# The router on rows without their norm's root, expert 0's rows by 0/1 multiplications, and the ranks inside expert 0

**Profiler page.** How to read it: one execution, slowest core, us unless ns; L and a number is a source line. 1 busy time by engine, 2 the same in 40 slices (tenths; PEclk the granted TensorE clock), 3 DMA queues, 4 the chain that set the end, 5 groups by cost and what they waited for, 6 DMA issues and landing times.

```text
span 1606.7 us, 21436 instructions
## 1 busy us (share of the span) xinstructions
PE 1374.6 (86%) x8287; PEld 731.9 (46%) x8287; DVE 423.8 (26%) x808; ACT 286.8 (18%) x505; POOL 292.6 (18%) x291
## 2 busy tenths in 40 slices
PE   4798977787899668999999989999999999976565
PEld 2356753353699634443444434344443434433222
DVE  2257245543113342121100212021121212111233
ACT  1213444334244110111000101001011100000001
POOL 1337523231177020101011010101101000101000
PEclk9799988898999768999999999999998999988677
DMA  9676887685654727999999999999999999999993
GB/s 332 260 269 228 318 286 280 249 311 210 238 182 138 284 92 260 426 422 427 425 423 425 424 423 413 426 399 423 425 410 422 391 426 406 425 425 422 423 413 149
DMA packets 93257, 551.62 MB, mean 343 GB/s; under 512 B 12571, under 2 KB 12679, under 8 KB 56706
## 3 DMA queue, kind: packets, MB, share of 16 engines
q1 hardware_dynamic: 73936, 492.20, 75.9%
q0 software_dynamic: 17648, 50.30, 8.5%
q10 hardware_dynamic: 1570, 7.73, 1.3%
HBM read 540.35 MB, written 17.83 MB: 347 GB/s over the span
## 4 chain that ended last, share of the span: by engine, by line
PE 57%; DMA 30%; DVE 6%; ACT 3%; issue 2%; POOL 1%; ACTq 0%; SPq 0%; POOLq 0%; DVEq 0%
PE PS L1663 51%; DMA wide<-in_w_down 14%; DMA wide<-in_w_gu 9%; PE PS L1841 4%; DMA ring<-in_w_in 3%; DMA arena<-choice_rows 1%; DMA arena<-in_x_sample 1%; POOL WL L646 1%; DMA ring<-in_cache_sb_v 1%; DMA ring<-in_w_ada 1%; PE PS L2040 1%; PE PS L2021 0%; PE PS L1817 0%; ACT WL L801 0%; DVE arena L1540 0%
## 5 line engine op out<-in xcount | busy, mean ns | idle before, releaser
L1663 PE MATMUL PS<-wide,arena 128*32 128x256 f32 (+2 forms) x4416 | 789.2, 516 | 88.1 <-DMA wide<-in_w_gu 49.5
L1663 PEld LDWEIGHTS PS<-wide,arena 128*32 128x32 f32 (+2 forms) x4416 | 321.8, 143 | 528.8 <-issue 385.2
L646 POOL TENSOR_TENSOR WL<-ring,WL 128x1024 fp32r<-128x1024 f32 x48 | 119.3, 2498 | 129.7 <-ACT WL L801 129.6
L716 POOL DMA_INDIRECT choice_rows<-arena,rows_of x28 | 28.7, 1026 | 592.5 <-ACT arena L1067 374.0
L1663 PE MATMUL PS<-WH,WL 128*128 128x288 f32 x768 | 105.8, 298 | 7.9 <-POOL WL L646 3.2
L1663 PEld LDWEIGHTS PS<-WH,WL 128*128 128x128 f32 x768 | 103.9, 190 | 11.7 <-issue 5.1
L801 ACT ACTIVATE WL<-ring 128x1024 fp32r<-128x1024 f32 x56 | 58.2, 1055 | 148.1 <-DMA ring<-in_w_in 91.9
L1663 PE MATMUL PS<-WL,WH 128*128 128x512 f32 (+1 forms) x288 | 72.9, 414 | 10.5 <-DVE WH L1204 5.5
L1546 DVE TENSOR_SCALAR arena<-PS 128x256 f32<-128x256 f32 (+1 forms) x23 | 12.2, 529 | 260.4 <-PE PS L1663 260.1
L1075 ACT ACTIVATE arena<-arena 128x256 f32<-128x256 f32 (+1 forms) x23 | 11.5, 500 | 381.1 <-DVEq L1547 381.1
L1663 PE MATMUL PS<-ring,arena 128*32 128x512 f32 x256 | 63.2, 670 | 16.9 <-DMA ring<-in_cache_sb_v 14.0
(11 more groups left out here) (280 smaller groups left out, 1145.7 us busy)
## 6 DMA issues: line engine op xcount, KB each, us to landing
wide<-in_w_gu SPq DMA_DIRECT2D x128, 2048.0 KB, 21.5
wide<-in_w_down SPq DMA_DIRECT2D x128, 1024.0 KB, 25.4
ring<-in_w_ada SPq DMA_DIRECT2D x24, 1024.0 KB, 6.8
ring<-in_w_in SPq DMA_DIRECT2D x20, 1024.0 KB, 8.1
ring<-in_cache_sb_k SPq DMA_DIRECT2D x32, 256.0 KB, 4.5
ring<-in_cache_sb_k POOLq DMA_DIRECT2D x32, 256.0 KB, 5.3
ring<-in_cache_sb_v SPq DMA_DIRECT2D x32, 256.0 KB, 4.1
ring<-in_cache_sb_v POOLq DMA_DIRECT2D x32, 256.0 KB, 4.9
```

The lines of the kernel that those rows point to most:

```text
L646: pool.tensor_tensor(low, raw_half(h), high.bitcast(F32), ALU.subtract).then_inc(mix_low, 1)
L716: pool.indirect_dma_start((Y4 if isinstance(it, int) else Y4_late).rearrange("t (h n) -> (t h) n", h=n), bass.IndirectOffsetOnAxis(ap=rows ...
L1663: return T.matmul(out, lhsT, rhs, start=start, stop=stop, skip_group_check=True)
```

**Old kernel.**

| what | before |
|---|---|
| time, median of 3 runs (lowest to highest) | 1611.82 us (1611.12 to 1613.33) |
| span of the profiled execution | 1606.7 us |
| TensorE busy, share of the span | 1374.6 us, 86% |
| VectorE, ScalarE, GpSimd busy | 423.8, 286.8, 292.6 us |
| mean granted clock of TensorE | 0.906 of full speed |
| moved between memory and the core | 551.62 MB, mean 343 GB/s |
| chain of work that ended last | TensorE 57%, DMA 30%, VectorE 6% |

**Reference program.**

```python
def rms_norm(x, g):
    return x * lax.rsqrt(jnp.mean(x * x, axis=-1, keepdims=True) + NORM_EPS) * g

x  = x + ga1 * merge_branches(...)                      # residual rows after attention
h2 = rms_norm(x, g_norm2) * (1.0 + sc2) + sh2           # sc2, sh2: one row per sequence
logits = h2 @ w_router + b_router                       # (288, 32)
top_logit, top_e = lax.top_k(logits, 4)
gate = jax.nn.softmax(top_logit, axis=-1)
# each expert e takes the rows of h2 that chose it:
gu = rows @ w_gu[e] + b_gu[e]                           # (n, 2048)
g, u = jnp.split(gu, 2, axis=-1)
g, u = jnp.minimum(g, 7.0), jnp.clip(u, -7.0, 7.0)
y  = ((u + 1.0) * g * jax.nn.sigmoid(1.702 * g)) @ w_down[e] + b_down[e]
x  = x + ga2 * (sum over the token's four experts of gate * y)
```

**Change tried.** The router's product is taken on `x * gain` without the norm's root and without the shift: weights are held still and the 288 rows stream past, in four groups of 32 columns of the array, and so are the sums of squares. Both are turned, and each token's root is applied to its logits and, in ScalarE's copy, to its turned row. The shift's part of the logits and the turned shift are computed earlier, inside the attention stage. The mask of expert 0 alone is formed first; its 128 rows are picked by 24 multiplications with a 0/1 matrix straight from the rows on the core, in place of a fetch from memory. The ranks' places, and the row numbers for turns 0 to 2, are worked out between the chunks of expert 0's first product; the list of experts is formed ahead of the gates. The rows are still written to memory for the later experts.

The diff, cut to its core (buffers and semaphores left out, indented less); the first part is GpSimd's, then ScalarE's, VectorE's and TensorE's:

```diff
-pool.wait_ge(h2_out, 32)
 pool.memset(XR[0], 0.0)
 chain(pool.memset(XR[1], 0.0))
+for n in range(4):
+    i, hf = divmod(n, 2)
+    part = h2n[:, i, 512 * hf:512 * hf + 512]
+    pool.wait_ge(rt_copy, n + 1)
+    pool.tensor_tensor(part, part, shift_n[:, 0, 512 * hf:512 * hf + 512], ALU.add).then_inc(h2_added, 1)
+biases(0, 0)
+pool.wait_ge(h2_out, 32)
 pool.wait_ge(zeroed, 16 * (NTOK * TOPK // P))
-n_big = 0
-for it in range(-3, NE):
+n_big = 1
+for it in range(-2, NE):
     if it + 3 < NE:
         fetch_rows(it + 3, (it + 3) % BUFS, WAYS[it + 3])
-    if it == -2:
-        biases(0, 0)
-        n_big += 1
     if 1 <= it + 2 < NE and WAYS[it + 2] == 1:
...
 act.wait_ge(oh_copy, 2)
+def copy_shift(n):
+    kind, hf = SHIFTS[n]
+    m = (P, NSM)[kind]
+    act.wait_ge(sn_fill, n + 1)
+    act.activation(shift_n[0:m, kind, 512 * hf:512 * hf + 512], PS[0:m, 6 + n % 2, :], ACT.Copy).then_inc(sn_copy, 1)
 branch_high(0)
 mix_highs(24, 30)
+copy_shift(0)
+copy_shift(1)
 gate_sigmoid(0)
 mix_highs(30, 32)
+copy_shift(2)
+copy_shift(3)
 copy_product(3)
...
+act.preload_act_table_set("sqrt_and_others")
 for c in range(2):
...
     act.wait_ge(x1_ready, c + 1)
-    act.activation(hT[:, half, :], xT[:, half, :], ACT.Square).then_inc(sq_ready, 1)
-rstd(1)
+    act.activation(squares[:, half, :], xT[:, half, :], ACT.Square).then_inc(sq_ready, 1)
+act.wait_ge(lg_fill, 1)
+act.activation(LT, PS[:, 1, 0:NTOK], ACT.Copy).then_inc(lt_copy, 1)
+act.wait_ge(ms_ready, 2)
+act.activation(rt, rt, ACT.Sqrt).then_inc(rstd_ready, 1)
+act.wait_ge(rstd_ready, 2)
 def softmax_exp():
...
-for n in range(6):
+for n in range(4):
     i, q = divmod(n, 2)
-    m = TILES[i][1]
     act.wait_ge(rt_fill, n + 1)
-    act.activation(h2n[0:m, i, 512 * q:512 * q + 512], PS[0:m, n, :], ACT.Copy).then_inc(rt_copy, 1)
-act.wait_ge(rt_copy, 6)
+    act.activation(h2n[:, i, 512 * q:512 * q + 512], PS[:, H_BANKS[n], :], ACT.Copy,
+                   scale=rt[:, i:i + 1]).then_inc(rt_copy, 1)
+softmax_exp()
+act.wait_ge(h2_added, 4)
 act.dma_start(H2[0:NPR, :].rearrange("(a p) n -> p a n", p=P), h2n[:, 0:2, :]).then_inc(h2_out, 16)
+act.wait_ge(h2_tail, 2)
 act.dma_start(H2[NPR:NTOK, :], h2n[0:NSM, 2, :]).then_inc(h2_out, 16)
-softmax_exp()
...
+dve.wait_ge(po_copy, 8)
+V.tensor_copy(shift_x.rearrange("p m (b t) -> p m b t", t=NNEW),
+              modT[:, 3 * DT:4 * DT, 1:9].unsqueeze(3).to_broadcast([P, DT, NSEQ, NNEW])).then_inc(shx_ready, 1)
 branch_low(0)
+dve.wait_ge(slt_fill, 1)
+V.tensor_copy(shift_lt[:, 0:P], PS[:, 5, 0:1].to_broadcast([P, P]))
+V.tensor_copy(shift_lt[:, P:P + NSM].rearrange("p (b t) -> p b t", t=NNEW),
+              PS[:, 5, 1:9].unsqueeze(2).to_broadcast([P, NSEQ, NNEW])).then_inc(slt_ready, 1)
...
     TT(low, raw_half(h), high.bitcast(F32), ALU.subtract).then_inc(mix_low, 1)
+def groups_of(ap):
+    return ap.rearrange("p (g e) -> p e g", g=4)
+dve.wait_ge(slg_fill, 1)
+V.tensor_reduce(shift_lg[:, 0, :], groups_of(PS[:, 5, P:2 * P]), AX.X, ALU.add)
+chain(V.tensor_reduce(shift_lg[0:NSM, 1, :], groups_of(PS[0:NSM, 5, 2 * P:3 * P]), AX.X, ALU.add))
+TT(shift_lg[:, 0, :], shift_lg[:, 0, :], brt, ALU.add)
+chain(TT(shift_lg[0:NSM, 1, :], shift_lg[0:NSM, 1, :], brt[0:NSM, :], ALU.add))
+dve.sem_inc(slg_ready, 1)
+V.memset(LG, 0.0)
+V.memset(pos, -1.0)
+V.memset(val, 0.0)
 for s in range(4):
...
     dve.sem_inc(x1_ready, 1)
-norm(1)
-V.tensor_copy(gx.rearrange("p m (b t) -> p m b t", t=NNEW),
-              modT[:, 5 * DT:6 * DT, 1:9].unsqueeze(3).to_broadcast([P, DT, NSEQ, NNEW])).then_inc(gx_ready, 1)
-chain(V.memset(LG, 0.0))
-chain(V.memset(pos, -1.0))
-chain(V.memset(val, 0.0))
-dve.wait_ge(lg_fill, 1)
-TT(LG[:, 0:2, :], c3(PS[:, 6, 0:2 * NE], NE), brt.unsqueeze(1).to_broadcast([P, 2, NE]), ALU.add)
-chain(TT(LG[0:NSM, 2, :], PS[0:NSM, 6, 2 * NE:3 * NE], brt[0:NSM, :], ALU.add))
+    for m in range(4 * c, 4 * c + 4):
+        TS(hT[:, m, 0:NPR], xT[:, m, 0:NPR], gs[:, 1, m, 0:1], None, ALU.mult)
+    hs = hT[:, 4 * c:4 * c + 4, NPR:NTOK].rearrange("p m (b t) -> p m b t", t=NNEW)
+    TT(hs, xs, gs[:, 1, 4 * c:4 * c + 4, 1:9].unsqueeze(3).to_broadcast(shape), ALU.mult).then_inc(xg_ready, 1)
+dve.wait_ge(ssq_done, 2)
+V.tensor_copy(ST, PS[:, 2, 0:NTOK]).then_inc(st_copy, 1)
+dve.wait_ge(lt_turned, 1)
+V.tensor_reduce(rt[:, 0:2], PS[:, 0, P:3 * P].rearrange("p (i g e) -> p i g e", i=2, g=4)[:, :, :, 0], AX.X, ALU.add)
+chain(V.tensor_reduce(rt[0:NSM, 2:3], PS[0:NSM, 0, 3 * P:4 * P].rearrange("p (g e) -> p g e", g=4)[:, :, 0], AX.X, ALU.add))
+chain(TS(rt, rt, 1.0 / D, EPS, ALU.mult, ALU.add))
+V.reciprocal(rt, rt).then_inc(ms_ready, 1)
+V.tensor_reduce(LG[:, 0:2, :], PS[:, 3, 0:2 * P].rearrange("p (i g e) -> p i e g", i=2, g=4), AX.X, ALU.add)
+chain(V.tensor_reduce(LG[0:NSM, 2, :], groups_of(PS[0:NSM, 3, 2 * P:3 * P]), AX.X, ALU.add))
+dve.wait_ge(rstd_ready, 2)
+for i, (a, m) in enumerate(TILES):
+    last = STT(LG[0:m, i, :], LG[0:m, i, :], rt[0:m, i:i + 1], shift_lg[0:m, i // 2, :], ALU.mult, ALU.add)
+chain(last)
 for i in range(NT):
...
+first_of = choice[:, :, :, 0]
+chain(TS(first_of, f8[:, :, 0:TOPK], 0.0, None, ALU.is_equal))
+chain(V.tensor_reduce(first_msk, first_of, AX.X, ALU.add))
+dve.sem_inc(first_mask, 1)
 full = [P, NT, TOPK, NE]
...
+dve.wait_ge(first_fill, 1)
+at_first = PS[:, 5, 0:NT]
+chain(STT(first_pos[:, 0:2], at_first[:, 0:2], 1.0, first_msk[:, 0:2], ALU.add, ALU.mult))
+chain(STT(first_pos[0:NSM, 2:3], at_first[0:NSM, 2:3], 1.0, first_msk[0:NSM, 2:3], ALU.add, ALU.mult))
+for i, (a, m) in enumerate(TILES):
+    last = TS(onehot[0:m, i, :], iota[0:m, :], first_pos[0:m, i:i + 1], -1.0, ALU.subtract, ALU.is_equal)
+last.then_inc(oh_ready, 1)
+for hf in range(2):
+    part = slice(512 * hf, 512 * hf + 512)
+    dve.wait_ge(rt_fill, 5 + hf)
+    STT(h2n[0:NSM, 2, part], PS[0:NSM, H_BANKS[4 + hf], :], rt[0:NSM, 2:3], shift_n[0:NSM, 1, part],
+        ALU.mult, ALU.add).then_inc(h2_tail, 1)
 dve.wait_ge(cnt_fill, 1)
-V.tensor_copy(counts, PS[:, 7, NT * NE:(NT + 1) * NE])
-chain(STT(key, PS[:, 7, NT * NE:(NT + 1) * NE], float(NE), order, ALU.mult, ALU.add))
+V.tensor_copy(counts, PS[:, 4, 0:NE])
+chain(STT(key, PS[:, 4, 0:NE], float(NE), order, ALU.mult, ALU.add))
 chain(TT(pairs, key.unsqueeze(2).to_broadcast([P, NE, NE]), key.unsqueeze(1).to_broadcast([P, NE, NE]), ALU.is_gt))
...
 V.tensor_copy(val[:, :, :, 2], token.unsqueeze(2).to_broadcast([P, NT, NE]))
-dve.wait_ge(rank_fill, 1)
-STT(pos[:, 0:2, :], c3(PS[:, 7, 0:2 * NE], NE), 1.0, ranked_msk[:, 0:2, :], ALU.add, ALU.mult)
-chain(STT(pos[0:NSM, 2, :], PS[0:NSM, 7, 2 * NE:3 * NE], 1.0, ranked_msk[0:NSM, 2, :], ALU.add, ALU.mult))
-chain(TS(pos, pos, -1.0, None, ALU.add))
+V.tensor_copy(gx.rearrange("p m (b t) -> p m b t", t=NNEW),
+              modT[:, 5 * DT:6 * DT, 1:9].unsqueeze(3).to_broadcast([P, DT, NSEQ, NNEW])).then_inc(gx_ready, 1)
+def rank_places():
+    dve.wait_ge(rank_fill, 1)
+    STT(pos[:, 0:2, :], c3(PS[:, 4, 0:2 * NE], NE), 1.0, ranked_msk[:, 0:2, :], ALU.add, ALU.mult)
+    chain(STT(pos[0:NSM, 2, :], PS[0:NSM, 4, 2 * NE:3 * NE], 1.0, ranked_msk[0:NSM, 2, :], ALU.add, ALU.mult))
+    chain(TS(pos, pos, -1.0, None, ALU.add))
...
-place(RANKS[0], WAYS[0])
+expert_ids()
+rank_places()
 gates()
...
 place(RANKS[1], WAYS[1])
-expert_ids()
 for n in (1, 2):
...
 new_values(3)
+for k in range(DT):
+    g = k % 4
+    last = mm(PS[NE * g:NE * g + NE, 5, 0:9], wr[:, k, :], modT[:, 3 * DT + k, :], k < 4, k >= 4)
+last.then_inc(slt_fill, 1)
+def turn_shift(n):
+    kind, hf = SHIFTS[n]
+    m = (P, NSM)[kind]
+    if n >= 2:
+        pe.wait_ge(sn_copy, n - 1)
+    for k in range(4):
+        f = 4 * hf + k
+        src = shift_x[:, f, :] if kind else modT[:, 3 * DT + f, 0:1].to_broadcast([P, P])
+        last = T.transpose(PS[0:m, 6 + n % 2, k * P:(k + 1) * P], src, ident)
+    last.then_inc(sn_fill, 1)
 for hh in range(8):
...
         values(3, hh - 1)
+        if hh == 1:
+            turn_shift(0)
+            turn_shift(1)
+        if hh == 3:
+            pe.wait_ge(slt_ready, 1)
+            T.transpose(PS[:, 5, P:2 * P], shift_lt[:, 0:P], ident)
+            T.transpose(PS[0:NSM, 5, 2 * P:3 * P], shift_lt[:, P:P + NSM], ident).then_inc(slg_fill, 1)
+        if hh == 5:
+            pe.wait_ge(shx_ready, 1)
+            turn_shift(2)
+            turn_shift(3)
         s, kh = hh // 4, hh // 2 % 2
...
         turned(0, hP, 0, DT, only=(2 * kh, 2 * kh + 1))
+pe.wait_ge(sn_copy, 4)
 turn_product(3)
...
 pe.wait_ge(oh_copy, 4)
+pe.wait_ge(slg_ready, 1)
 for s in range(4):
...
 assert n == NSTREAM
-sum_squares(1)
-pe.wait_ge(h_ready, 3)
-for i, (a, m) in enumerate(TILES):
-    for k in range(DT):
-        last = mm(PS[0:m, 6, NE * i:NE * i + NE], hT[:, k, a:a + m], wr[:, k, :], k == 0, k == DT - 1)
-last.then_inc(lg_fill, 1)
-for q in range(6):
-    i, hf = divmod(q, 2)
+for c in range(2):
+    pe.wait_ge(xg_ready, c + 1)
+    for g in range(4):
+        k = 4 * c + g
```

(100 more changed lines are left out.)

**Outcome.** New time over old: 0.9884, so faster.

The changed kernel took 1591.01 us, the median of four runs (1588.88 to 1592.91), beside 1611.47 us before (four runs, 1605.78 to 1613.33): 20.5 us less. The ratio is 0.9884 with a 95% interval of 0.9860 to 0.9908, so 14.8 to 22.6 us faster; the ratio itself is worth 18.7 us.

A forecast was written before the change was run, and what follows sets the result against it. It took the router, which nothing hides, to delay the stream of expert weights behind it. Some 25 us sooner, less 3, 2 and 1 given back, plus up to 2, made about 20 us faster: 1591.5 us, between 1585 and 1599.

The forecast's parts named there:

- from the output projection to expert 0: From finished residual rows (532.3 us) to expert 0's first multiplication (584.0 us): start at 556 to 561, some 25 us sooner.
- work on the shift in the attention stage: The shift's 18 turns and eight small products, in a stretch where TensorE is always busy, give back 3 us.
- ranks and gathers inside expert 0, and ahead of its activations: Ranks and gathers inside expert 0 give back 2 us; the last of them ahead of VectorE's activations, 1 us.
- a clock that rises sooner: Around expert 0, denser work might raise TensorE's clock earlier, bringing back up to 2 us.
- The 24 multiplications that pick expert 0's rows: Before expert 0's product, 128 columns each: 0.22 us apiece, 5.3 us in all at full clock, 10 at half.
- the gains: On VectorE, first after the finished residual rows at 532.3 us: 2 us.
- logits and squares: In the router, on the way to expert 0: 4 to 5 us.
- the turns: In the router, after logits and squares: 2.5 us.
- root, top four, mask and 0/1 columns: In the router, ahead of the multiplications that pick expert 0's rows: about 8 us.
- The way to slower: Ranking behind the first rows delays expert list and expert 1's row fetch; a 25 us TensorE stall gives 1617 us; slower 0.03.

**Why the prediction was right.**

The main cause of the 20.5 us is a shorter wait ahead of expert 0. TensorE came from the end of the output projection to expert 0's first product in 29.2 us instead of 54.0, and the end followed: in seven traces of six kernels the turn that closes expert 0's activations started between 603.0 and 624.6 us, and the end came 982.1 to 983.2 us after it in every one. Behind that point nothing the change did matters by more than 1 us.

The prediction forecast 1591.5 us, 20 us faster, as a sum of four terms:

| term | forecast | measured between the traces |
|---|---|---|
| from the output projection to expert 0 | 25 less | 54.0 to 29.2: 24.8 less |
| work on the shift in the attention stage | 3 more | 5.2 more, 2.7 of it up to the end of the shift's work |
| ranks and gathers inside expert 0, and ahead of its activations | 2 + 1 more | product 32.12 to 34.33, activations 8.5 to 9.3: 3.0 more |
| a clock that rises sooner | 0 to 2 less | nothing: first chunk 10.2 us both times |

**The way to expert 0** was right, both as a whole and in its largest piece. The 24 multiplications that pick expert 0's rows were given 5.3 us at full clock and 10 at half; they took 8.6, at a granted clock of 0.52 to 0.78. The 5.3 was low: with the old router put back they ran at 1.00 and took 6.12. It was read off 28.3 us for 32 multiplications of 512 columns, a row that holds three small ones more, as a quarter of the time for a quarter of the columns. The other pieces evened out: the gains took 3.4 us (2 forecast), logits and squares 2.2 (4 to 5), the turns 3.2 (2.5), and root, top four, mask and 0/1 columns 8.2 (8).

**The attention stage** was mis-sized. Up to the end of the shift's work the changed kernel lost 2.7 us (34.1 to 36.7 us from the same multiplications at 412.3 and 412.4 us), close to the 3 forecast, but not by the way forecast. The prediction added the turns' time to a stretch in which TensorE is busy throughout, 470 to 501 us. They ran earlier, up to 429 us, where TensorE has idle time. About 1.0 of the 2.7 us are two copies of the turned shift on ScalarE, which stand in the chain at 427.5 us, and 1.4 are 112 multiplications that are the same in both kernels (before, then changed; start, length, what):

```profile
429.54 16.81 PE PS L1663 x112
```

```profile
430.95 18.18 PE PS L1747 x112
```

They ran at a granted clock of 1.00 before and 0.92 with the change, and took 18.2 to 19.2 us in all five traces with the shift's work, 16.8 and 16.9 in the two without. So the cost does go with the shift's work, but that it came near 3 is in part luck. A further 2.5 us went in the output projection, which took 28.37 us at a granted clock of 0.90 instead of 25.87 at 1.00: behind 3 us without work it began at 0.50 and was at 1.00 from 513 us on, while in the kernel before it began at 1.00 behind as long a gap. The shift's work is not shown to be the reason: with the old router put back, and no such work, the projection took 27.40 us at 0.94. The clock there differs between executions and was not forecast.

**The sum** of the measured terms, 24.8 less 5.2 less 3.0, is 16.6 us, and the two profiled spans differ by 15.6; the medians differ by 20.5 with an interval from 14.8 to 22.6. The missing 1.0 us lies behind expert 0's activations, 983.1 us to the end instead of 982.1. The rest is the choice of executions: a run takes 1.8 us more than its span here (1592.91 and 1591.1), so the profiled execution before, at an estimated 1608.5 us, was 3.0 us under its median, and the profiled one of the change, at 1592.91, 1.9 over. What sets the runs of one kernel apart, up to 7.6 us before, is not shown. The mechanism was right; that the median meets the forecast within 1 us is luck, since between the traces the sum was 3 to 4 us too high.

**The way to slower** that the prediction named, that the ranking now behind expert 0's rows would hold back expert 1, came true in part and cost nothing. The list of experts was there at 568.6 us, in time; but expert 1's weights started at 588.8 us although their first buffer was free at 574.6, because they queue behind a row of biases whose buffer GpSimd still held, and GpSimd had waited until 579.6 us for VectorE's gates, which stand behind the ranks that are now worked out inside expert 0. With three of the four chunks queued ahead of that row they started at 569.7, and the kernel's ratio was 0.9879 (0.9839 to 0.9918) against 0.9884. TensorE was the chain there, not memory.

**Which half brought it.** With only the old router put back, the way from the same multiplications of the attention stage (at 407 to 412 us) to the turn that closes expert 0's activations was 3.7 us longer than with the change; with only the old rows and ranks put back, 9.8 us longer, each good to 1 or 2 us; by the ratios of the timed runs it is 6.6 and 12.4. The new router has the top four begin 13.0 us after the projection instead of 26.9, yet most of that is given back, against the trace with the old router: 2.6 us up to the end of the shift's work, 1.0 in the projection, 1.1 between the top four and the gather, 2.5 in the gather (8.63 us against 6.12) and 3.0 in expert 0's product (34.33 against 31.29). The old router, coming out of 8.0 us of unbroken logits, meets the last two at full clock. The prediction did not split the gain and so did not see that.

**What to carry to other kernels.**

Where a long stream can't start before one point, measure from that point to the end in several traces: if the distance is constant, as the 982 to 983 us here, all the gain is in reaching it, and idle memory beside it may cost nothing. Work moved off such a path is worth what the path gains less what the new, sparser stretch loses in TensorE's clock; in the one trace with the old router back and expert 0's new rows, the 37 us behind eight microseconds of unbroken logits were 5.5 us shorter. That the logits are the reason is not shown. Let the first consumer take its operand straight from the core and do the general bookkeeping behind it: that was the larger half here.

**What the runs showed of the hardware.**

Some instructions of VectorE take longer while GpSimd works. The same two, in the changed kernel while GpSimd adds the shift, with GpSimd's row among them:

```profile
548.21 5.24 POOL L744 TENSOR_TENSOR arena<-arena 128x512 f32<-128x512 f32 x4 [8.03 <-ACT arena L1063]
...
549.64 1.09 DVE L1489 CAST small<-i 128x24 f32<-128x24 uint32 x1
...
551.29 1.03 DVE L1497 TENSOR_TENSOR arena<-small,cst 128x384 f32<-128x384 f32 x1
```

and with the old router put back, where GpSimd has nothing to do there:

```profile
554.91 0.18 DVE L1437 CAST small<-i 128x24 f32<-128x24 uint32 x1
...
555.66 0.56 DVE L1445 TENSOR_TENSOR arena<-small,cst 128x384 f32<-128x384 f32 x1
```

That is 0.9 and 0.5 us on the path for adds that were meant to run beside it. A small comparison with a constant between the two took 0.17 us beside the adds and 0.18 without them, so not every instruction is held. The gains lose more: of the four in the first row below, the second took 2.45 us, from 537.88 to 540.33, and the others 0.33 to 0.35. GpSimd cleared two buffers meanwhile, up to 540.18:

```profile
537.61 3.23 DVE L1464 TENSOR_SCALAR hT<-xT,gs 128x256 f32<-128x256 f32 x4
...
538.32 0.97 POOL L738 MEMSET arena<- 128x1024 f32 x1
539.21 0.97 POOL L739 MEMSET arena<- 128x1024 f32 x1
```

The changed kernel moved that clearing there, from behind the write of the rows, and it costs some 2.1 us of the way to expert 0, if the overlap is the reason; no run took it away. The Trainium skill (SBUF — State Buffer, SBUF: two separate sides) has VectorE and GpSimd share a pair of ports under an exclusive lock, held for the whole instruction, for certain of their instructions. A cast that waits 0.9 us behind one add of 1.3, and a gain that ends 0.15 us after the second clearing, agree with it.

TensorE's clock is not a matter of the last gap alone. It fell to 0.52 in the gather of the changed kernel (553.3 to 558.0 us) with TensorE busy throughout, and with three more multiplications in the 3 us gap ahead of the gather it fell too, to 0.53. With the old router put back it stood at 0.50 through the unbroken logits and at 1.00 from 557 us on. In the kernel before, the same logits were followed by turns at 0.56, and behind a wait of TensorE of 5.6 us the clock stood at 0.50 from 564 to 584 us. The Trainium skill (TensorE: Matmul & The Clock Gate, Part 1) says that "activity releases the throttle"; the run with the old router agrees, while the fall behind three added multiplications is not explained by it.

GpSimd's first spread of a row of biases begins about 6 us after GpSimd turns to it. In the changed kernel the last thing it needed was done at 579.6 us, GpSimd's queue shows an instruction `MODIFY_POOL_CONFIG` at 580.1, and the spread began at 585.9, with nothing shown between. In the kernel before these two stand at 585.4 and 591.2 us, and with the old router put back at 578.8 and 584.6. The eight later spreads of the changed kernel have no such instruction ahead of them.
